# DeltaNet mixer on Trainium2: the split of five PSUM banks between two roles moves from two and three to three and two

### What does this kernel compute?

```python
def gdn_chunked(q, k, v, g, beta, s0):
    ...
    decay = jnp.exp(jnp.where(tril, gc[..., :, None] - gc[..., None, :], -jnp.inf))
    kb = kc * bc[..., None]
    a_mat = jnp.where(strict, jnp.einsum('nbhcd,nbhsd->nbhcs', kb, kc) * decay, 0.0) + jnp.eye(C, dtype=jnp.float32)
    u = lax.linalg.triangular_solve(a_mat, vc * bc[..., None], left_side=True, lower=True, unit_diagonal=True)
    w = lax.linalg.triangular_solve(a_mat, kb * jnp.exp(gc)[..., None], left_side=True, lower=True, unit_diagonal=True)
    qk = jnp.einsum('nbhcd,nbhsd->nbhcs', qc, kc) * decay
    ...
    def step(s, xs):
        u_n, w_n, qk_n, qd_n, kd_n, gl_n = xs
        v_new = u_n - jnp.einsum('bhcd,bhde->bhce', w_n, s)
        o_n = jnp.einsum('bhcd,bhde->bhce', qd_n, s) + jnp.einsum('bhcs,bhse->bhce', qk_n, v_new)
        s = s * jnp.exp(gl_n)[..., None, None] + jnp.einsum('bhcd,bhce->bhde', kd_n, v_new)
        return s, o_n

def gated_delta_mix(h, w_in, conv_w, a_log, dt_bias, norm_g, w_out, s0):
    qkv, z, gates = jnp.split(h @ w_in, [DN_QKV, DN_QKV + DN_HEADS * DN_DV], axis=-1)
    qkv = jax.nn.silu(dwconv_seq(qkv, conv_w)).astype(f32)
    ...
    o = rmsnorm(o, norm_g) * jax.nn.silu(z.astype(f32).reshape(B, T, DN_HEADS, DN_DV))
    y = o.reshape(B, T, DN_HEADS * DN_DV).astype(h.dtype) @ w_out
```

### Which lines change?

The pool of g_A and g_D in the woven rounds gets banks 0, 1 and 2, that of g_B banks 3 and 4. The pool of the last output projection (gdnD) stays at banks 0 to 3. ScalarE's tanh after a convolution gets a wait for VectorE's last read of the tanh buffer, and the first decay product waits until ScalarE has read bank 4 (g_egl). Nothing is computed otherwise.

```diff
--- before.py
+++ after.py
@@ -872,7 +872,7 @@
                 pe.wait_ge(*S("h").at(l, 0, tt, 7))
         for j, tt in G_PROJ:
             t0, t1 = TILES[tt]
-            b, old = B.take("gA", [0, 1], *(("g_z", h, tt) if j == 3 else ("g_cp", h, j, tt)))
+            b, old = B.take("gA", [0, 1, 2], *(("g_z", h, tt) if j == 3 else ("g_cp", h, j, tt)))
             if old:
                 pe.wait_ge(*S(old[0]).at(*old[1]))
             for kc in range(8):
@@ -882,7 +882,7 @@
         pe.wait_ge(*S("g_dg").at(h))
         for j, tt in G_CONV:
             pe.wait_ge(*S("g_halo").at(h, j))
-            b, old = B.take("gA", [0, 1], "g_qkv", h, j, tt)
+            b, old = B.take("gA", [0, 1, 2], "g_qkv", h, j, tt)
             if old:
                 pe.wait_ge(*S(old[0]).at(*old[1]))
             for tap in range(5):
@@ -890,7 +890,7 @@
                                M.g_CP[:, j, 2 * tt:2 * tt + 2, tap:tap + 256], start=(tap == 0), stop=(tap == 4))
             mm.then_inc(*S("g_conv_ps").inc(h, j, tt))
             yield
-        b, old = B.take("gA", [0, 1], "g_qe", h)
+        b, old = B.take("gA", [0, 1, 2], "g_qe", h)
         pe.wait_ge(*S(old[0]).at(*old[1]))
         pe.wait_ge(*S("g_sq").at(h))
         for i in range(2):
@@ -898,13 +898,13 @@
                 mm = pe.matmul(ps[b][:, i * 8 + ti:i * 8 + ti + 1], M.g_SQ[i][:, ti * 128:(ti + 1) * 128], M.ones_bf[:, 0:1])
         mm.then_inc(*S("g_ssq_ps").inc(h))
         yield
-        b, old = B.take("gA", [0, 1], "g_kt", h)
+        b, old = B.take("gA", [0, 1, 2], "g_kt", h)
         pe.wait_ge(*S(old[0]).at(*old[1]))
         for ti in range(NTI):
             mm = pe.transpose(ps[b][:].bitcast(BF16)[:, ti * 128:(ti + 1) * 128], M.g_k[h % 3][:, ti * 128:(ti + 1) * 128], M.ident)
         mm.then_inc(*S("g_kt_ps").inc(h))
         yield
-        b, old = B.take("gA", [0, 1], "g_vs", h)
+        b, old = B.take("gA", [0, 1, 2], "g_vs", h)
         pe.wait_ge(*S(old[0]).at(*old[1]))
         for ti in range(NTI):
             mm = pe.transpose(ps[b][:].bitcast(BF16)[:, ti * 128:(ti + 1) * 128], M.g_VT[:, ti * 128:(ti + 1) * 128], M.ident)
@@ -921,13 +921,14 @@
                 if h == 0 and st[1] == 0:
                     pe.wait_ge(*S("g_sel").at())
                     pe.wait_ge(*S("g_rl").at())
-                b, old = B.take("gB", [2, 3, 4], "g_er", h, st[1])
+                    pe.wait_ge(*S("g_egl").at())
+                b, old = B.take("gB", [3, 4], "g_er", h, st[1])
                 pe.wait_ge(*S(old[0]).at(*old[1]))
                 pe.matmul(ps[b][:], M.g_SEL[:, d * 8 + h, :], M.g_R3[:, t0:t1]).then_inc(*S("g_bc_ps").inc(h, st[1]))
             elif st[0] == "mk":
                 d, hf = G_HALF[st[1]]
                 t0, t1 = TILES[hf]
-                b, old = B.take("gB", [2, 3, 4], "g_e", h, st[1])
+                b, old = B.take("gB", [3, 4], "g_e", h, st[1])
                 pe.wait_ge(*S(old[0]).at(*old[1]))
                 pe.matmul(ps[b][:], M.g_SEL[:, d * 8 + h, :], M.g_R3[:, t0:t1], start=True, stop=False)
                 pe.matmul(ps[b][:], M.g_SEL[0:64, d * 8 + h, :], M.g_RL[0:64, t0:t1], start=False, stop=False)
@@ -935,7 +936,7 @@
                     mm = pe.matmul(ps[b][:, i * 128:(i + 1) * 128], M.ident, M.nmask[:, d, :], start=False, stop=(i == 3))
                 mm.then_inc(*S("g_mk_ps").inc(h, st[1]))
             elif st[0] == "kq":
-                b, old = B.take("gB", [2, 3, 4], "g_nq", h, st[1], 1)
+                b, old = B.take("gB", [3, 4], "g_nq", h, st[1], 1)
                 pe.wait_ge(*S(old[0]).at(*old[1]))
                 for i in range(2):
                     ti = 2 * st[1] + i
@@ -944,7 +945,7 @@
                 mm.then_inc(*S("g_kq_ps").inc(h, st[1]))
             elif st[0] == "tr":
                 d = st[1]
-                b, old = B.take("gB", [2, 3, 4], "g_t", h, d)
+                b, old = B.take("gB", [3, 4], "g_t", h, d)
                 pe.wait_ge(*S(old[0]).at(*old[1]))
                 pe.wait_ge(*S("g_w0").at(h, d))
                 for ti in range(NTI):
@@ -952,7 +953,7 @@
                 mm.then_inc(*S("g_tr_ps").inc(h, d))
             elif st[0] == "Y":
                 lv, d, hf = st[1:]
-                b, old = B.take("gB", [2, 3, 4], "g_y", h, lv, d, hf)
+                b, old = B.take("gB", [3, 4], "g_y", h, lv, d, hf)
                 pe.wait_ge(*S(old[0]).at(*old[1]))
                 pe.wait_ge(*S("g_nl").at(h, lv, d))
                 pe.wait_ge(*(S("g_t").at(h, d) if lv == 0 else S("g_dt").at(h, lv - 1, d)))
@@ -962,7 +963,7 @@
             elif st[0] in ("dT", "dW"):
                 lv, d = st[1:]
                 sz = G_SIZES[lv]
-                b, old = B.take("gB", [2, 3, 4], "g_dt" if st[0] == "dT" else "g_dw", h, lv, d)
+                b, old = B.take("gB", [3, 4], "g_dt" if st[0] == "dT" else "g_dw", h, lv, d)
                 pe.wait_ge(*S(old[0]).at(*old[1]))
                 pe.wait_ge(*S("g_y").at(h, lv, d, 1))
                 if lv > 0:
@@ -1026,7 +1027,7 @@
         pe.wait_ge(*S("g_og").at(4 * g + 3))
         for oc in range(8):
             for tt, (t0, t1) in enumerate(TILES):
-                b, old = B.take("gA", [0, 1], "x", "gdn", g, oc, tt)
+                b, old = B.take("gA", [0, 1, 2], "x", "gdn", g, oc, tt)
                 pe.wait_ge(*S(old[0]).at(*old[1]))
                 for k in range(4):
                     c0 = k * 1024 + oc * 128
@@ -1371,6 +1372,7 @@
             yield
         for j, tt in G_CONV:
             act.wait_ge(*S("g_conv_ps").at(h, j, tt))
+            act.wait_ge(*(S("g_z").at(h, tt) if j == 1 else S("g_qkv").at(h, {0: 1, 2: 0}[j], tt)))
             act.activation(M.g_TH[tt], M.freed_by("g_qkv", h, j, tt)[:], AF.Tanh, scale=0.5).then_inc(*S("g_ct").inc(h, j, tt))
             yield
         act.wait_ge(*S("g_qkv").at(h, 2, 1))
```

### Where does the old version spend its time?

One profiled execution on the slowest core, in us unless ns is written; L12 is line 12 of the kernel. 1 busy time (PEld: TensorE's weight loads), 2 busy tenths in 40 slices (PEclk: granted clock), 3 DMA queues, 4 the chain that ended last, 5 costly groups with the idle time before them and its releaser, 6 DMA issues.

```text
span 2673.9 us, 41619 instructions; the slowest of 8 cores (2661.6 to 2673.9 us)
## 1 busy us (share of the span) xinstructions
PE 2140.0 (80%) x13849; PEld 1119.2 (42%) x14024; DVE 1668.6 (62%) x2437; ACT 1183.7 (44%) x2671; POOL 119.4 (4%) x185
## 2 busy tenths in 40 slices
PE   1989998677667666765899876778589997989996
PEld 0644443234444444453344334444334443834442
DVE  0237886655656567564788755445578875058885
ACT  2444332655555555553533242665653325254332
POOL 1000000000000000000000000000000000000000
PEclk9999999887778779865899987888699998989998
DMA  9996432332313322323523212534543335312321
GB/s 185 134 143 92 80 57 38 46 47 39 57 27 54 56 41 41 54 43 75 93 46 64 50 32 35 94 66 79 85 79 62 64 60 85 64 25 44 70 44 63
DMA packets 100700, 174.72 MB, mean 65 GB/s; under 512 B 7312, under 2 KB 80016, under 8 KB 93840
## 3 DMA queue, kind: packets, MB, share of 16 engines
q0 software_dynamic: 82288, 154.35, 36.0%
q1 hardware_dynamic: 18208, 17.68, 2.3%
HBM read 315.86 MB, written 10.50 MB: 122 GB/s over the span
## 4 chain that ended last, share of the span: by engine, by line
PE 68%; DVE 12%; ACT 9%; issue 8%; DMA 3%; DVEq 0%; ACTq 0%; POOL 0%; POOLq 0%
PE ps L759 11%; PE ps L775 11%; PE ps L815 8%; PE ps L790 5%; PE ps L725 4%; PE ps L828 4%; PE ps L1109 4%; PE ps L879 3%; PE ps L745 2%; PE ps L889 2%; DMA scr<-w_ada 2%; DVE scr L1847 1%; PE ps L960 1%; PE ps L706 1%; DVE scr L1680 1%
## 5 line engine op out<-in xcount | busy, mean ns | idle before, releaser
L1680 DVE SCALAR_TENSOR_TENSOR scr<-scr,cwT_s 128x1024 f32<-128x1024 bf16 x408 | 523.9, 1284 | 34.2 <-DVE scr L1680 0.5
L1289 ACT ACTIVATE scr<-scr,cbT_s 128x1024 f32<-128x1024 f32 x88 | 101.1, 1149 | 387.1 <-DVE scr L1680 387.1
L1600 DVE SCALAR_TENSOR_TENSOR X<-ps,MOD,X 128x512 f32<-128x512 f32 x160 | 119.8, 749 | 191.8 <-PE ps L746 103.2
L1308 ACT CAST scr<-ps 128x512 bf16<-128x512 f32 x176 | 103.4, 589 | 249.6 <-PE ps L775 249.6
L775 PE MATMUL ps<-H,slot 128*128 128x512 bf16 x711 | 171.5, 393 | 22.6 <-ACT H L1250 21.0
L759 PE MATMUL ps<-H,slot 128*128 128x512 bf16 x722 | 168.8, 384 | 8.9 <-DVE scr L1666 8.0
L1266 ACT ACTIVATE scr<-X 128x512 bf16<-128x512 f32 x144 | 89.5, 627 | 189.4 <-DVE X L1600 143.7
L775 PE MATMUL ps<-H,scr 128*128 128x512 bf16 x648 | 152.6, 385 | 7.6 <-ACT H L1250 6.3
L879 PE MATMUL ps<-H,slot 128*128 128x512 bf16 x490 | 138.7, 434 | 22.7 <-ACT H L1250 9.9
L790 PE MATMUL ps<-scr 128*128 128x512 bf16 x592 | 149.3, 391 | 7.0 <-ACT scr L1313 7.0
L759 PE MATMUL ps<-H,scr 128*128 128x512 bf16 x657 | 151.9, 382 | 3.5 <-DVE scr L1666 2.7
(11 more groups left out here) (300 smaller groups left out, 3662.5 us busy)
## 6 DMA issues: line engine op xcount, KB each, us to landing
slot<-w_ada POOLq DMA_DIRECT2D x38, 1024.0 KB, 12.0
slot<-w_up POOLq DMA_DIRECT2D x23, 1024.0 KB, 9.5
scr<-w_up POOLq DMA_DIRECT2D x21, 1024.0 KB, 12.5
scr<-w_down POOLq DMA_DIRECT2D x24, 448.0 KB, 6.9
scr<-w_ada POOLq DMA_DIRECT2D x10, 1024.0 KB, 20.9
slot<-dn_wh POOLq DMA_DIRECT2D x8, 1024.0 KB, 10.7
slot<-ml_wh POOLq DMA_DIRECT2D x8, 896.0 KB, 8.7
slot<-tab POOLq DMA_DIRECT2D x5, 1024.0 KB, 12.2
```

The costliest lines, as they stand in the source:

```text
L1600: return dve.scalar_tensor_tensor(M.X[:, oc, t0:t1], p[:], gate[:, oc:oc + 1], M.X[:, oc, t0:t1], ALU.mult, ALU.add)
L1680: dve.scalar_tensor_tensor(acc, gp[:, dr:dr + 16, dc:dc + 64], M.cwT[:, w:w + 1], base, ALU.mult, ALU.add).then_inc(*S("ffn_tap").inc(l, c ...
```

### How long did it take before?

| | |
|---|---|
| time, median of 3 runs | 2804.23 us (2708.7 to 2892.37) |
| profiled execution, its own time | 2675.51 us |
| profiled execution, span of the slowest core | 2673.9 us |
| TensorE matmul busy | 2140.0 us (80%) |
| VectorE busy | 1668.6 us (62%) |
| ScalarE busy | 1183.7 us (44%) |
| granted TensorE clock, mean of the cores | 0.888 to 0.894 |

### What did the forecast say?

TensorE's one woven order was taken as bound by waits that stop it, not by matmul time or another engine alone. 2804 us, minus 1 for the third bank, plus 16 for the lost one, gave 2819 us, range 2700 to 2895.

### What happened to the run time?

The edit cost 2.4% of the run time.

The changed kernel takes 2745.46 us (median of 5 runs). Its ratio to the kernel before is **1.0239, 95% interval [1.0199, 1.0278]**: slower by about 64 us on a base of 2678.82 us, one of the runs before made beside it. The 2804.23 us that stood ahead as the time before held executions in which one die ran at a lower clock; the ratio leaves these out on both sides.

What follows compares the result with a forecast made beforehand.

Steps and rivals of the forecast that it cites:

- The third bank gives the projections next to nothing: Projections and convolutions of the DeltaNet rounds: TensorE hardly ever waited for banks 0 and 1, so 1 us was credited.
- the tanh's waits: ScalarE's tanh after a convolution: its new waits only repeat what sharing two banks used to enforce; no time added.
- The price of the lost bank: Inverse: a step must wait for the release two steps back; 48 us if nothing absorbs it, 16 us kept.
- two waits in a level: Inverse: second dT waits 0.4 us and second dW 0.6 us for VectorE's subtractions, 1.0 us a level.
- kept a third: Inverse: Y's existing idling and the recurrence's stops absorb much of the 48 us; 16 us stays, as an estimate.
- the level that was read for the price: Inverse, timeline of the kernel before: second dT due near 1099.7, second dW started at 1101.15; gave 1.0 us a level.
- slower by over 2%: Whole kernel: the outcome of a slowdown beyond 2%, given a chance of 0.12.
- The strongest way to the faster side: Projections and convolutions run early, VectorE's 21.0 us tanh idling goes, inverse hides its waits: 2783 us; faster by over 2%: 0.08.

### Why the direction was right and the size was not

**The main cause.** The work that makes decays, scores and the inverse lost one of its three PSUM banks. With that part of the change alone, everything else as before, the kernel took 1.0205 times as long ([1.0161, 1.0249]), against 1.0239 ([1.0199, 1.0278]) for the whole change; with two banks for the inverse only it took 1.0131 ([1.0045, 1.0216]). In the DeltaNet stage, from the first projection to the start of the last output projection on the slowest core, TensorE's idle time ahead of the inverse's products rose from 44.4 to 142.4 us and ahead of decays and scores from 1.2 to 19.9. TensorE goes through one woven order, so each such stop holds up projections and recurrence too. The stage grew by 67.5 of the 69.2 us by which the profiled span grew.

**The third bank gives the projections next to nothing: right.** The prediction credited 1 us, because from 700 us on the projections had waited 1.1 us for VectorE and the convolutions not at all. In the whole stage the projections idled 22.7 us before and 19.3 after, and 19.8 with their two banks kept and the bank taken from the other side alone; the convolutions idled 15.2 us before and 16.6 after. What is left of the projections' 19.3 is mostly the norm ahead of the stage (9.9), a weight load (5.1) and one wait for ScalarE's copy (2.6). Of the tanh's waits too the prediction was right: in the changed kernel ScalarE's tanh of the convolutions waited 81.9 us for TensorE, and no row of its waits names VectorE.

**The price of the lost bank: the term that was mis-sized.** One level of the inverse has four products Y, two for each direction, which ScalarE copies out of PSUM, and then dT and dW of the first direction and of the second, which VectorE subtracts. The prediction priced two waits in a level, the second dT and the second dW for VectorE's subtractions, at 1.0 us, made that 48 us over 6 levels and 8 heads, and kept a third, 16 us. The loss was 64 us. The two waits exist: 0.55 and 1.03 us in one level, and the waits of dT and dW for VectorE are 48.1 us in all against 1.3 before. That this meets the 48 us is in part luck, since it comes from 41 stops of up to 3.4 us and not from 1.0 us in every level. Put in alone these waits cost a ratio of 1.0032, about 9 us. The price failed in what it left out:

- The Y products wait for ScalarE's copies of Y, and dT and dW as well: 52.2 us after, 4.7 before. Right behind the level that was read for the price, the kernel before has such a copy, and its lateness could have been read there: it began 2.03 us after its product (1103.14 to 1105.17), since ScalarE makes it in its own order, behind a table load of 1.28 us and a tanh.
- Decays and scores wait 19.9 us where they waited 1.2.
- The waits for VectorE that Y had before (31.8 us) did not go away when dT and dW began to wait; 34.6 us of them stand after.

**How much is absorbed.** A third was kept as an estimate, and as a share of all that was added it was close: 98.0 + 18.7 = 116.7 us of idle came to the inverse, decays and scores, the recurrence gave back 68.2 (138.2 to 70.0) and other groups 6.6, and 41.9 remained, 36%. So of the sum it was the 48 us that was too small, not the third. But a share of the idle time does not price single waits. With the second direction's Y alone waiting for ScalarE's copies of the first direction's, 28 us of idle came to the inverse and the kernel took 1.0007 times as long ([0.9987, 1.0028]); with the second dT and dW alone waiting for VectorE it took 1.0032; with both, 1.0091 ([1.0073, 1.0109]), more than the two added up. Why the two add up to more is open: TensorE's idle time does not show it. No single pair of waits that was tried is the loss, and two banks for the inverse, at 1.0131, bring one pair more that was not tried alone, the first dT and dW waiting for ScalarE's copies of the second direction's Y.

**The rest of the stage.** Idle explains 41.9 of the 67.5 us. The other 25.8 is TensorE's busy time in the stage, 518.3 us before and 544.1 after, at a mean granted clock of 0.79 and 0.78; the prediction's sum had no such term. The median of the eight cores rises from 521.8 to 543.6 us, to 541.5 with the bank taken from decays, scores and inverse alone, and to no more than 525.1 with two banks for the inverse only. So it came with the lost bank, once decays and scores had lost it too, and not with the projections' third. Part of it may be the clock and part how overlapping matmuls are recorded; no run separates the two, and it stays open.

**The forecast time.** 2819 us came out 74 us above the measured 2745.46 although the loss was put too low by three quarters, because it was added to 2804.23 us, and the runs of the kernel before that the ratio compares with took 2678 to 2709 us. That 2745.46 lies between 2700 and 2895 is luck as far as the mechanism goes: the spread of the runs before had set the width. The chance of slower by over 2% (0.12) was too small for the same reason as the price, though the measured interval, from 1.0199 on, only just leaves room for less than 2%. The strongest way to the faster side, that projections and convolutions run early and VectorE's 21.0 us of idling for the tanh goes, did not come: that wait grew over the stage from 45.4 to 73.6 us, and to 65.1 with the bank taken from the other side alone.

The Trainium skill, "Perfetto Trace Analysis", section "Optimizing Tensor Performance", says that independent matmul groups should rotate through different PSUM banks so that ScalarE's and VectorE's evacuation of one overlaps the next group's matmuls. The traces agree, and add which group: with a bank taken from decays, scores and inverse the kernel takes 1.0205 times as long, while the projections' idle time is 19.8 us with two banks and 19.3 with three.

### What carries over to other kernels?

Before moving a buffer from one role to another, list for each taker the release that it will wait for with one buffer fewer, on every engine that releases, and read from the timeline how late that release comes in its own engine's order. In a woven in-order program a role's need follows from the dependent steps between its takes and not from the size of its matmuls: here the big projections were content with two banks, and the small dependent products needed three. Do not price such waits one by one and add them up: here two pairs that cost ratios of 1.0007 and 1.0032 alone cost 1.0091 together. Price all of them together, and set against it what the other waits of the same engine can give back: of the 116.7 us of idle added here, the recurrence gave back 68.2.

### What did the runs show of the hardware that was not expected?

A release by ScalarE came late more for what stood ahead of it than for its own length. The copy of one Y product takes 0.58 us, but in one level of the changed kernel it began 2.04 us after the matmul's start (1156.74 to 1158.78), behind a table load of 1.28 and a tanh of 0.60 us, and TensorE stood for 2.12 us. In the kernel before, a copy was as late (1103.14 to 1105.17), and TensorE did not stand for it: the next Y products had a bank to spare.
